# Expert stage with in-place remainders on VectorE and wider units of the up projections

### What is the reference?

```python
logits = u @ w_router                                    # (256, 8)
top_logit, top_e = lax.top_k(logits, 2)
top_w = softmax(top_logit)
# tokens are sorted by expert, in blocks of up to 128 slots
yb = (silu(xe @ w1[e]) * (xe @ w3[e])) @ w2[e]           # w1, w3: (1024, 2816); w2: (2816, 1024)
y = zeros((256, 1024)).at[slot_tok].add(yb * slot_w)
```

### Which lines change?

- VectorE alone takes the remainder of a whole unit, and writes it over the raw slot (`moe_lo` lies on `moe_raw`). GpSimd takes no remainders any more.
- There are 8 raw slots instead of 6, and 4 high parts instead of 3; high parts and remainders are made 3 units ahead instead of 2. A slot is loaded again when TensorE has used its unit, no longer when the remainder is out.
- A unit of w1 or w3 is 2 rows (of 128) by 1024 columns instead of 4 by 512. There are 3 column blocks of 1024, 1024 and 768 columns instead of 5 of 512 and 1 of 256; a block has 8 units, and an expert 35 units instead of 33. Silu and product of a block are two operations each, and there is one buffer for each. The transposes still come in six groups, after units 8, 9, 16, 17, 24 and 25.
- At the end of an expert ScalarE writes the high part of the output straight from PSUM, and VectorE the remainder with one operation a half.
- GpSimd builds the one-hot matrices `pick`.
- The loop has all eight experts in its body instead of two.

```diff
-RAW_RING, RING, AHEAD = 6, 3, 2
-moe_raw = at("moe_raw", [P, RAW_RING, 2048], F32, R0)
-moe_hi = at("moe_unit_hi", [P, RING, 2048], F32R, R0 + RAW_RING * 8192)
-moe_lo = at("moe_unit_lo", [P, RING, 2048], F32R, R0 + (RAW_RING + RING) * 8192)
-M0 = R0 + (RAW_RING + 2 * RING) * 8192
+SLOTS, RING, AHEAD, EARLY = 8, 4, 3, 6
+moe_raw = at("moe_raw", [P, SLOTS, 2048], F32, R0)
+moe_lo = at("moe_unit_lo", [P, SLOTS, 2048], F32R, R0)
+moe_hi = at("moe_unit_hi", [P, RING, 2048], F32R, R0 + SLOTS * 8192)
+M0 = R0 + (SLOTS + RING) * 8192
...
 plan = []
-for _b in range(NB - 1):
-    plan += [(w, 4 * half, 4, _b * 512, 512) for w in (w1, w3) for half in range(2)]
-plan += [(w, 0, KD, (NB - 1) * 512, 256) for w in (w1, w3)]
+for _b, _w in enumerate(WIDE):
+    plan += [(w, 2 * pair, 2, _b * 1024, _w) for w in (w1, w3) for pair in range(KD // 2)]
...
+def load_moe(sp, x, v):
...
-    slot = (U * x + v) % RAW_RING
-    src = w[:, bass.ds(expert, 1), k:k + a, c:c + b].rearrange("p e k n -> p (e k) n")
+    slot = (U * x + v) % SLOTS
+    src = w[:, (x + v // U) % NE, k:k + a, c:c + b]
     sp.dma_start(unit_part(moe_raw, slot, v), src).then_inc(raw_m[slot], 16)
...
-    h1_end = [4 * b + 1 for b in range(NB - 1)] + [up - 2]
-    h3_end = [4 * b + 3 for b in range(NB - 1)] + [up - 1]
-    turn_after = [h1_end[b + 1] for b in range(NB - 2)] + [up - 1, up + 1]
+    h1_end = [8 * b + 3 for b in range(NB)]
+    h3_end = [8 * b + 7 for b in range(NB)]
+    turn_after = [h3_end[q // 2] + 1 + q % 2 for q in range(NG)]
+    turn_k = [4] * (NG - 1) + [2]
...
     def hi(act, i, x, v):
-        act.wait_ge(raw_m[raw_slot(x, v)], 16 * (2 * U // RAW_RING) * i + 16 * ((U * x + v) // RAW_RING + 1))
-        act.activation(moe_hi[:, v % RING, :], moe_raw[:, raw_slot(x, v), :], ACT.Copy).then_inc(hi_m, 1)
...
+        at_unit = U * x + v
+        act.wait_ge(raw_m[at_unit % SLOTS], 16 * (NE * U // SLOTS) * i + 16 * (at_unit // SLOTS + 1))
+        n = cols_in(v)
+        act.activation(moe_hi[:, at_unit % RING, 0:n], moe_raw[:, at_unit % SLOTS, 0:n], ACT.Copy).then_inc(hi_m, 1)
+
+    def lo(dve, i, x, v):
+        at_unit = U * x + v
+        dve.wait_ge(hi_m, NE * U * i + at_unit + 1)
+        n = cols_in(v)
+        dve.tensor_tensor(moe_lo[:, at_unit % SLOTS, 0:n], moe_raw[:, at_unit % SLOTS, 0:n],
+                          moe_hi[:, at_unit % RING, 0:n].bitcast(F32), ALU.subtract).then_inc(lo_m, 1)
+
+    def build_pick(pool, nn):
...
-                experts = [sp.snap((2 * i + x) % NE) for x in range(3)]
-                for x in range(2):
-                    for v in range(RAW_RING, U + RAW_RING):
-                        split = sp.snap(2 * U * i + (U * x + v - RAW_RING + 1))
-                        sp.wait_ge(lo_dve, split)
-                        sp.wait_ge(lo_pool, split)
+            for v in range(EARLY, SLOTS):
+                load_moe(sp, 0, v)
+            with sp.Fori(0, passes) as i:
+                for x in range(NE):
+                    for v in range(SLOTS, U + SLOTS):
+                        sp.wait_ge(used, sp.snap(NE * U * i + (U * x + v - SLOTS + 2)))
                         sp.sem_inc(slot_free, 1)
-                        load_moe(sp, experts[x + v // U], x, v)
...
-            for v in range(AHEAD):
-                lo(pool, 0, 0, v, CUT, 2048, lo_pool)
-            with pool.Fori(0, passes * (NE // 2)) as i:
-                for x in range(2):
-                    for v in range(AHEAD, U + AHEAD):
-                        lo(pool, i, x, v, CUT, 2048, lo_pool)
+            build_pick(pool, 0)
+            with pool.Fori(0, passes) as i:
+                for x in range(NE):
+                    n = NE * i + x
+                    pool.wait_ge(put_sum, n + 1)
+                    pool.sem_inc(pick_turn, 1)
+                    build_pick(pool, n + 1)
...
                         for b in range(NB):
                             if u == h1_end[b] + 1:
-                                w = plan[h1_end[b]][4]
                                 act.wait_ge(g_done, NB * n + b + 1)
-                                act.activation(silu[:, b % 2, 0:w], ps[b % 2][:, 0:w], ACT.Silu).then_inc(silu_out, 1)
-                            if u == turn_after[b] + 1:
-                                k = 4 if b < NB - 1 else 2
-                                act.wait_ge(turned, NB * n + b + 1)
-                                act.activation(gT[0][:, 4 * b:4 * b + k, :],
-                                               ps[4 + b % 2][:, 0:k * P].rearrange("p (k s) -> p k s", k=k),
+                                for j in range(2):
+                                    w = min(512, WIDE[b] - 512 * j)
+                                    ins = act.activation(silu[:, 512 * j:512 * j + w], ps[j][:, 0:w], ACT.Silu)
+                                ins.then_inc(silu_out, 1)
+                        for q in range(NG):
+                            if u == turn_after[q] + 1:
+                                k = turn_k[q]
+                                act.wait_ge(turned, NG * n + q + 1)
+                                act.activation(gT[0][:, 4 * q:4 * q + k, :],
+                                               ps[4 + q % 2][:, 0:k * P].rearrange("p (k s) -> p k s", k=k),
                                                ACT.Copy).then_inc(hi_out, 1)
                         for p in range(2):
                             if u == gather_after + 2 * p + 1:
                                 xe_out(copy, n + 1, p, 0, xe_act, act)
                     act.wait_ge(used, U * n + U + 1)
                     act.wait_ge(ws_out, n + 1)
-                    act.activation(ytmp[:, 0:512], ps[6][:, :], ACT.Copy, scale=w_slot[:, 0:1])
-                    act.activation(ytmp[:, 512:D], ps[7][:, :], ACT.Copy, scale=w_slot[:, 0:1]).then_inc(ye_out, 1)
+                    act.wait_ge(combined, 4 * n + 4)
+                    for half in range(2):
+                        act.activation(ye[0][:, half * 512:(half + 1) * 512], ps[6 + half][:, :], ACT.Copy,
+                                       scale=w_slot[:, 0:1]).then_inc(ye_out, 1)
...
-            with dve.Fori(0, passes * (NE // 2)) as i:
-                for x in range(2):
-                    n = 2 * i + x
-                    step = LoopSteps(dve_loop, 1, n)
+            with dve.Fori(0, passes) as i:
+                for x in range(NE):
+                    n = NE * i + x
                     for u in range(U):
-                        lo(dve, i, x, u + AHEAD, 0, CUT, lo_dve)
+                        lo(dve, i, x, u + AHEAD)
                         if u in (2, 3):
...
                         for b in range(NB):
                             if u == h3_end[b] + 1:
-                                w = plan[h3_end[b]][4]
-                                dve.wait_ge(silu_out, NB * n + b + 3)
+                                dve.wait_ge(silu_out, NB * n + b + 2)
                                 dve.wait_ge(used, U * n + h3_end[b] + 2)
-                                dve.tensor_tensor(prod[:, b % 2, 0:w], silu[:, b % 2, 0:w], ps[2 + b % 2][:, 0:w],
-                                                  ALU.mult).then_inc(g_done, 1)
-                            if u == turn_after[b] + 2:
-                                k = 4 if b < NB - 1 else 2
-                                dve.wait_ge(hi_out, NB * n + b + 1)
-                                dve.tensor_tensor(gT[1][:, 4 * b:4 * b + k, :],
-                                                  ps[4 + b % 2][:, 0:k * P].rearrange("p (k s) -> p k s", k=k),
-                                                  gT[0][:, 4 * b:4 * b + k, :].bitcast(F32), ALU.subtract).then_inc(lo_done, 1)
-                        if u == up + 1:
-                            build_pick(dve, None, n + 1)
+                                if b:
+                                    dve.wait_ge(turned, NG * n + 2 * b)
+                                for j in range(2):
+                                    w = min(512, WIDE[b] - 512 * j)
+                                    ins = dve.tensor_tensor(prod[:, 512 * j:512 * j + w], silu[:, 512 * j:512 * j + w],
+                                                            ps[2 + j][:, 0:w], ALU.mult)
+                                ins.then_inc(g_done, 1)
+                        for q in range(NG):
+                            if u == turn_after[q] + 2:
+                                k = turn_k[q]
+                                dve.wait_ge(hi_out, NG * n + q + 1)
+                                dve.tensor_tensor(gT[1][:, 4 * q:4 * q + k, :],
+                                                  ps[4 + q % 2][:, 0:k * P].rearrange("p (k s) -> p k s", k=k),
+                                                  gT[0][:, 4 * q:4 * q + k, :].bitcast(F32), ALU.subtract).then_inc(lo_done, 1)
                         for p in range(2):
                             if u == gather_after + 2 * p + 1:
```

(176 more changed lines are left out.)

2 lines of the change are left out of this document (1 added, 1 removed).

### What does the profiler show before the change?

The page is one execution under the profiler, slowest core; times in us unless marked ns, Lnnn a source line. Parts: engine busy times, 40 slices in busy tenths (PEclk is TensorE's granted clock), DMA queues, the critical chain, the costliest instruction groups (busy, mean ns, idle before and its releaser), DMA issues. The chain is left out here.

```text
span 3136.4 us, 35052 instructions
## 1 busy us (share of the span) xinstructions
PE 2739.4 (87%) x12871; PEld 2178.0 (69%) x12871; DVE 1451.2 (46%) x1832; ACT 1285.7 (41%) x1532; POOL 1511.7 (48%) x600
## 2 busy tenths in 40 slices
PE   4987999899888699996868898979599999999997
PEld 2774778687557588875665676747587777777775
DVE  2386312431422323202364324331477787778776
ACT  2421332331332333312421523333366676667765
POOL 0330344143123344433321643606198888879986
PEclk6988999999999899998888999989699999999999
DMA  6236233132112133321235532504399999989996
GB/s 193 81 121 202 81 89 93 34 89 86 41 41 81 42 95 99 99 81 55 71 104 163 146 94 81 146 15 121 122 339 316 320 338 331 324 312 335 347 311 241
DMA packets 271658, 492.34 MB, mean 157 GB/s; under 512 B 14576, under 2 KB 102928, under 8 KB 271376
## 3 DMA queue, kind: packets, MB, share of 16 engines
q1 hardware_dynamic: 271288, 490.18, 47.8%
q10 hardware_dynamic: 216, 0.07, 0.0%
HBM read 489.16 MB, written 1.05 MB: 156 GB/s over the span
## 5 line engine op out<-in xcount | busy, mean ns | idle before, releaser
L279 POOL TENSOR_TENSOR unit_lo<-raw_units,unit_hi 128x1024 fp32r<-128x1024 f32 x248 | 592.5, 2410 | 1123.3 <-ACT unit_hi L271 1123.3
L2114 POOL TENSOR_TENSOR moe_unit_lo<-moe_raw,moe_unit_hi 128x640 fp32r<-128x640 f32 x266 | 739.8, 2808 | 162.4 <-ACT moe_unit_hi L2109 162.2
L2114 DVE TENSOR_TENSOR moe_unit_lo<-moe_raw,moe_unit_hi 128x1408 fp32r<-128x1408 f32 x266 | 541.5, 2044 | 180.4 <-ACT moe_unit_hi L2109 179.0
L2109 ACT ACTIVATE moe_unit_hi<-moe_raw 128x2048 fp32r<-128x2048 f32 x266 | 510.1, 1919 | 275.7 <-PE bank L300 268.8
L271 ACT ACTIVATE unit_hi<-raw_units 128x1024 fp32r<-128x1024 f32 (+1 forms) x250 | 247.6, 1039 | 750.4 <-PE bank L300 584.5
L298 PE MATMUL bank<-unit_hi,hT_hi 128*128 128x512 f32 x880 | 352.0, 400 | 41.0 <-POOL unit_lo L279 13.6
L299 PE MATMUL bank<-unit_lo,hT_hi 128*128 128x512 f32 x880 | 348.1, 396 | 0.0
L300 PE MATMUL bank<-unit_hi,hT_lo 128*128 128x512 f32 x880 | 347.9, 395 | 0.0
L298 PE MATMUL bank<-moe_unit_hi,xe_T_hi 128*128 128x512 f32 (+1 forms) x768 | 297.0, 387 | 12.0 <-DVE moe_unit_lo L2114 8.5
L300 PE MATMUL bank<-moe_unit_hi,xe_T_lo 128*128 128x512 f32 (+1 forms) x768 | 289.5, 377 | 0.0
L299 PE MATMUL bank<-moe_unit_lo,xe_T_hi 128*128 128x512 f32 (+1 forms) x768 | 288.9, 376 | 0.0
(11 more groups left out here) (370 smaller groups left out, 4445.5 us busy)
## 6 DMA issues: line engine op xcount, KB each, us to landing
moe_raw<-in_moe_w SPq DMA_DIRECT2D x270, 1024.0 KB, 5.2
raw_units<-in_w_in SPq DMA_DIRECT2D x160, 512.0 KB, 3.8
ada_unit<-in_ada_w SPq DMA_DIRECT2D x40, 1024.0 KB, 5.3
raw_units<-in_ffn_w SPq DMA_DIRECT2D x66, 512.0 KB, 3.7
raw_units<-in_w_branch SPq DMA_DIRECT2D x48, 512.0 KB, 3.7
ada_first<-in_ada_w SPq DMA_DIRECT2D x8, 1024.0 KB, 12.0
raw_units<-in_w_out SPq DMA_DIRECT2D x16, 512.0 KB, 3.7
constants<-in_consts SPq DMA_DIRECT2D x1, 1124.0 KB, 5.2
```

Of the source, the lines that this page charges most:

```text
L279: eng.tensor_tensor(lo, whole, hi.bitcast(F32), ALU.subtract).then_inc(lo_ready, 1)
L2109: act.activation(moe_hi[:, v % RING, :], moe_raw[:, raw_slot(x, v), :], ACT.Copy).then_inc(hi_m, 1)
L2114: eng.tensor_tensor(moe_lo[:, s, a:b], moe_raw[:, raw_slot(x, v), a:b], moe_hi[:, s, a:b].bitcast(F32), ALU.subtract).then_inc(done, 1)
```

### How fast was the old version?

| what | value |
|---|---|
| time, median of 3 runs | 3139.25 us (3137.63 to 3141.74) |
| profiled execution, its own time | 3138.09 us |
| its span | 3136.4 us |
| TensorE busy over the span | 2739.4 us, 87% |
| VectorE, ScalarE, GpSimd busy | 46%, 41%, 48% |
| remainders on GpSimd, 640 columns | x266, 2808 ns each |
| remainders on VectorE, 1408 columns | x266, 2044 ns each |
| high parts on ScalarE, 2048 columns | x266, 1919 ns each |
| weight units of the expert stage | x270, 1024 KB, 5.2 us from issue to landing |

### What did the forecast say?

The prediction took TensorE, busy for 97%, to bound the expert stage, with the order of VectorE's steps deciding. 3139 + 69 for waits - 10 for other stalls and the shorter tail = 3198 us, range 3160 to 3222.

### Did it help?

New time over old: 1.0191, so slower.

The changed kernel takes 3199.63 us (median of 4 runs, 3199.19 to 3200.98), the kernel before 3140.11 us (median of 4, 3137.63 to 3141.74). The ratio is 1.0191, with a 95% interval of 1.0173 to 1.0209: slower by 59.5 us. The profiled execution has a span of 3197.9 us.

The account below looks back on a forecast made before the run.

Parts of the forecast that it names:

- The wait: TensorE before a block's transposes: product done 5.8 us after the block's end, one unit of 2.75 meanwhile, so 3.0 us; 69 over eight experts.
- The short one of an expert's three: Waits for products: forecast for the third, narrower block, some 2.6 us instead of 3.0; 8.6 us an expert.
- What the change wins: Expert stage: other stalls removed by the wider lead, and the shorter tail, about 10 us.
- the adds: Start of an expert: adds queue behind longer remainders, eating most of what the shorter chain at an expert's end wins.
- the shorter chain at an expert's end: End of an expert: scratch copy and its split go, about 3 us, bare only at the last.
- the bound: Expert stage: matmuls stay the same, so at most TensorE's stalls, about 25 us over 840, can be won.
- The rival of volume: Expert stage, posed with the experiments: VectorE with all remainders holds the stage, time stays above 3180 us; no chance given.

### Why was the prediction right, and where two of its terms were not?

**The main cause.** The change let TensorE transpose a block's product one unit after the block, while on VectorE the product stood behind the remainder of a later unit, which itself stood behind ScalarE's copy. TensorE stood still 24 times for 68.4 us in all. With only VectorE's order turned round, product first, the kernel took 3112.3 us instead of 3199.6; with only the transposes moved one unit later, 3115.1 us. The order of two steps costs 87 us, and without it the change would have been a gain of 25 us over the 3137.4 us that the kernel before took beside these runs.

**The wait (right).** The prediction put one wait at 3.0 us: 1.9 for the copy, 2.3 for the remainder, 1.4 for the product, 0.2 for handovers, less one unit of 2.75. Measured were 1.92, 2.29, 1.28 and in the timeline a stall of 3.00 us; the 24 stalls are 68.4 us where 69 were forecast. The short one of an expert's three stands elsewhere than forecast: it is the second, 2.56 us, because the copy and the remainder in front of that product are those of a unit of 1536 columns (1.49 and 1.76 us). The third, forecast at 2.6, is 2.94: its product is shorter (1.01 us), but VectorE was behind with its remainders there. The remainder's 2.3 us came from two lengths, 1.23 us for 1024 columns beside an idle GpSimd and 1.63 for 1408 where VectorE started first, 0.05 us ahead of GpSimd. That was the right pair to take it from: the mean of 1408 columns in the stage, 2044 ns, includes waiting for GpSimd and would have given 3 us.

**The dose.** With half of the remainder behind the product the waits fell to 47.1 us, by 21.3, where the queue in front had been cut by about 22. So the wait is the sum of what stands before the product, less what TensorE has to do.

**What the waits cost beside themselves (missed, 29 us).** The forecast took a stall at its length. After a stall of 3 us the granted clock in the kernel after stood at about a half (0.52 over one 4 us slice), so at the 1.2 GHz level instead of 2.4, and the unit behind took 5.2 us instead of 2.75. Over the stage TensorE was busy for 833.3 us with matmuls that take 804.2 with the product first. By the Trainium skill (TensorE: Matmul & The Clock Gate, What's actually happening), a clock gate in front of the array passes only half the pulses when the array has been idle, and all of them when it has been busy. The trace agrees: matmuls of 512 columns start 0.43 us apart behind such a stall, and 0.23 elsewhere. Not every stall is followed by it: the timelines show 17 slow stretches for 24 stalls of 2.9 us on average, 7 for 24 stalls of 2.0 us (half of the remainder in front), and none for stalls of at most 0.82 us (product first) or 0.54 us (transposes later). Length alone doesn't decide: with half of the remainder in front all 7 stand behind the stall after an expert's first block, 1.93 to 2.11 us, and none behind the one after its second block, 2.03 to 2.11 us. What else decides is open.

**What the change wins (too small, 10 us instead of 25).** The prediction bounded the win by the 25 us that TensorE was idle before, then let the adds, which come later at an expert's start, eat most of what the shorter chain at an expert's end gives. The adds cost little: TensorE waits for them 11.4 us, in the kernel after and with the product first alike, against 9.4 before. Over the stage 7 us of idle time went (27.8 to 20.9 us, of which 8.4 are still waits for products), and 16 us of matmul time (820.2 to 804.2 us), for which the bound had no room. Part of the 16 is clock. In the kernel before, TensorE stood for 1.72 us at the start of four experts, because the remainder it needed was queued on VectorE behind the copy and the split of the output (1.91 and 2.57 us); behind three of these stalls the clock fell:

```profile
2587.85 0.50 PE L298 MATMUL bank<-moe_unit_hi,xe_T_hi 128*128 128x512 f32 x1 [1.72 <-DVE moe_unit_lo L2114]
```

```profile
2588.00:2592.00 4.00, 4.00 (x11) 3.14 (x12) 4.00 (x2) 0.00 (x0) 1.21 (x1) 0.57 0.71 223
```

The three are followed by 22 matmuls 0.43 us apart instead of 0.23, so by some 4 to 5 us (an estimate). What the other 11 or 12 us of matmul time are isn't shown, and with it nearly half of the win. That the win came out at the 25 us of the bound is chance: it is made up of other things.

**Why the sum was right.** The forecast was 69 - 10 = 59 us. Measured are 87 us for the order and 25 for the rest, 62 us, where the two kernels are 59.5 apart (the 25 go by 3137.4 us for the kernel before, which is 2.7 below its time beside the kernel after). Both terms were too small, by 18 and by 15 us, and the errors cancelled. The direction and the mechanism were right on their own; the closeness of 3198 to 3199.6 is not.

**The rival of volume.** That VectorE is simply given too much was refuted. With the product first all remainders stay with VectorE, and the kernel took 3112.3 us. With 5/16 of every remainder back on GpSimd and the order left alone it took 3220.2 us, 20 more than with VectorE alone.

### What carries over to other kernels?

When a step of one engine waits for another engine's result, count what stands in front of that result in the other engine's list, and what that in turn waits for, and hold the sum against the work between the two; average load says nothing about it. If the last thing in the queue isn't needed for several units, put the short urgent one ahead of it: here one moved step is worth 87 us. Price a stall of TensorE of some microseconds at more than its length, here about 1.5 times, when the clock falls behind it.

### What did the runs show of the hardware?

In this stage a remainder split between VectorE and GpSimd is no faster than on VectorE alone. Alone, VectorE needs 2.29 us for 2048 columns. Split 1408 to 640, with both reading two SBUF operands, VectorE needs 1.97 us on average (1.62 to 3.00) and GpSimd 2.96, so a unit's pair takes longer than the unit of 2.75 us that it feeds. In a row of such pairs GpSimd takes 2.92 us each, from 2406.59 on, and VectorE, which starts about every 2.7 us, takes 1.62, 1.82, 2.00 and 2.21. Compare the starts: when VectorE starts its second at 2409.26, GpSimd has 0.3 us left of its first, and VectorE takes 0.2 us over its 1.62; at 2414.70 GpSimd has about 0.7 left of its third, and VectorE takes 0.59 more. And GpSimd's 2.92 us are close to VectorE's 1.62 and its own 1.54 (measured while VectorE did nothing) one after the other, 3.2. The Trainium skill (SBUF — State Buffer, Who interferes with whom) says that a VectorE instruction with two SBUF inputs contends with a GpSimd instruction that reads SBUF, and that the port pair they share is an exclusive lock. These rows agree, each engine held until the other is through, to 0.1 us on VectorE's side and 0.3 on GpSimd's.
